# Tail of an attention and mixture-of-experts layer: own ranks added a tile ahead, last norm in two passes, rows read in four pieces

### Which function is being tuned?

```python
# y: 8 rows of each token, one from each chosen expert; w: its 8 weights
routed = sum(w[:, k, None] * y[:, k] for k in range(8))
x = layer_norm(ALPHA * x + shared + routed, ln2_g, ln2_b)

def layer_norm(x, g, b):
    mu = jnp.mean(x, axis=-1, keepdims=True)
    var = jnp.mean(jnp.square(x - mu), axis=-1, keepdims=True)
    return (x - mu) * lax.rsqrt(var + LN_EPS) * g + b
```

### Which lines change?

The read of a tile is cut into four pieces: ranks 0 to 2, 5 and 6, 3 and 4, and 7. VectorE's multiply-adds of its own ranks become a function, called for tile 1 ahead of the sum of tile 0, for tile 2 ahead of the sum of tile 1, and for tile 3 right ahead of its own sum. A tile is normed right after it is summed: `(v - mean) * g` in one pass, which doesn't need the root, then `v * rstd + b` in two half passes. GpSimd keeps only the root. Each half of a tile is stored by a DMA of its own.

```diff
-PIECES = ((5, 8), (0, 3), (3, 5))
+PIECES = ((0, 3), (5, 7), (3, 5), (7, 8))
@@ SyncE
             for t in range(QT):
-                sp.wait_ge(out_made, t + 1)
-                sp.dma_start(out[0, t * P:(t + 1) * P, :], mT_nat(t)).then_inc(out_stored, 16)
-            sp.wait_ge(out_stored, 16 * QT)
+                for h in range(2):
+                    cols = slice(h * 512, (h + 1) * 512)
+                    sp.wait_ge(out_made, 2 * t + h + 1)
+                    sp.dma_start(out[0, t * P:(t + 1) * P, cols], mT_nat(t)[:, cols]).then_inc(out_stored, 16)
+            sp.wait_ge(out_stored, 16 * 2 * QT)
@@ TensorE
-                    pe.wait_ge(parts_in[t][1 if k < PIECES[1][1] else 2], 16)
+                    pe.wait_ge(parts_in[t][0 if k < PIECES[0][1] else 2], 16)
@@ VectorE
+            def own_ranks(t):
+                v = mT_nat(t)
+                for k in DVE_RANKS:
+                    dve.wait_ge(parts_in[t][1 if k < PIECES[1][1] else 3], 16)
+                    link(nc.vector.scalar_tensor_tensor(v, parts[:, t % 3, k, :], w8[:, t, k:k + 1], v, ALU.mult,
+                                                        ALU.add))
+
             def total(t):
                 v, m = mT_nat(t), mv[:, 4 * (t % 2):4 * (t % 2) + 2]
                 bank = G_BANK if t % 2 == 0 else X_BANK
-                dve.wait_ge(parts_in[t][0], 16)
-                for k in DVE_RANKS:
-                    link(nc.vector.scalar_tensor_tensor(v, parts[:, t % 3, k, :], w8[:, t, k:k + 1], v, ALU.mult,
-                                                        ALU.add))
                 dve.wait_ge(sum_done, t + 1)
@@
             def scale(t):
                 v, m = mT_nat(t), mv[:, 4 * (t % 2):4 * (t % 2) + 2]
+                link(nc.vector.scalar_tensor_tensor(v, v, m[:, 0:1], ln[:, 0, :], ALU.subtract, ALU.mult))
                 dve.wait_ge(rstd_made, QT + t + 1)
-                link(nc.vector.tensor_scalar(v, v, m[:, 0:1], m[:, 1:2], ALU.subtract, ALU.mult))
-                nc.vector.tensor_tensor(v, v, ln[:, 0, :], ALU.mult).then_inc(scaled, 1)
+                for h in range(2):
+                    cols = slice(h * 512, (h + 1) * 512)
+                    nc.vector.scalar_tensor_tensor(v[:, cols], v[:, cols], m[:, 1:2], ln[:, 1, cols], ALU.mult, ALU.add)\
+                        .then_inc(out_made, 1)
 
             dve.wait_ge(ln2_in, 32)
-            total(0)
-            for t in range(1, QT):
+            own_ranks(0)
+            for t in range(QT):
+                if t + 1 < QT - 1:
+                    own_ranks(t + 1)
+                if t == QT - 1:
+                    own_ranks(t)
                 total(t)
-                scale(t - 1)
-            scale(QT - 1)
+                scale(t)
@@ GpSimd
-            for t in range(QT + 1):
-                if t < QT:
-                    root(mv[:, 4 * (t % 2) + 1:4 * (t % 2) + 2], var_made, QT + t + 1, rstd_made)
-                if t >= 1:
-                    pool.wait_ge(scaled, t)
-                    nc.gpsimd.tensor_tensor(mT_nat(t - 1), mT_nat(t - 1), ln[:, 1, :], ALU.add).then_inc(out_made, 1)
+            for t in range(QT):
+                root(mv[:, 4 * (t % 2) + 1:4 * (t % 2) + 2], var_made, QT + t + 1, rstd_made)
```

### What does the profiler show before the change?

The page is one execution under the profiler, slowest core; times in us unless marked ns, Lnnn a source line. Parts: engine busy times, 40 slices in busy tenths (PEclk is TensorE's granted clock), DMA queues, the critical chain, the costliest instruction groups (busy, mean ns, idle before and its releaser), DMA issues.

```text
span 1393.2 us, 15961 instructions
## 1 busy us (share of the span) xinstructions
PE 1314.4 (94%) x6084; PEld 975.8 (70%) x6084; DVE 897.9 (64%) x1167; ACT 709.3 (51%) x863; POOL 399.3 (29%) x266
## 2 busy tenths in 40 slices
PE   7999999999989999988999999999999999999864
PEld 4989886666656776444588777877777777787721
DVE  4001116655665656564398888888888888888848
ACT  4232323333323221011288888887888888887710
POOL 3232312211232343007333323222222222233204
PEclk9999999999989999987999999999999999999978
DMA  4732201211111251531399999999999999999594
GB/s 154 258 105 75 69 20 58 75 39 38 57 38 58 74 198 38 220 113 39 126 382 386 371 377 368 374 371 365 366 368 369 368 369 371 370 368 373 221 380 170
DMA packets 66972, 311.36 MB, mean 223 GB/s; under 512 B 17661, under 2 KB 17789, under 8 KB 40401
## 3 DMA queue, kind: packets, MB, share of 16 engines
q1 hardware_dynamic: 47408, 276.64, 54.0%
q0 software_dynamic: 19488, 33.70, 6.4%
HBM read 305.74 MB, written 42.01 MB: 250 GB/s over the span
## 4 chain that ended last, share of the span: by engine, by line
PE 67%; DMA 22%; ACT 4%; DVE 4%; issue 2%; POOL 0%; POOLq 0%; SPq 0%; DVEq 0%; ACTq 0%
DMA raw<-in_w_gu 20%; PE PS L651 18%; PE PS L895 8%; PE PS L845 4%; PE PS L848 4%; PE PS L759 4%; PE PS L842 4%; PE PS L707 4%; ACT w_hi_e L1113 3%; PE PS L777 3%; PE PS L730 3%; PE PS L827 2%; PE PS L718 2%; PE PS L680 2%; PE PS L679 2%
## 5 line engine op out<-in xcount | busy, mean ns | idle before, releaser
L1430 DVE TENSOR_TENSOR w_lo_e<-raw,w_hi_e 128x2048 fp32r<-128x2048 f32 x192 | 433.8, 2282 | 3.2 <-ACT w_hi_e L1113 3.0
L1113 ACT ACTIVATE w_hi_e<-raw 128x2048 fp32r<-128x2048 f32 x192 | 368.4, 1919 | 111.1 <-DMA raw<-in_w_gu 72.1
L1646 POOL DMA_INDIRECT y_d<-y_slots,tab x64 | 113.7, 1777 | 426.6 <-PE PS L914 283.5
L1600 POOL TENSOR_TENSOR w_lo<-ring,w_hi 128x1024 fp32r<-128x1024 f32 x54 | 128.4, 2378 | 327.2 <-ACT w_hi L1020 327.2
L1273 DVE CUSTOM_DVE_ANT_0 region<-PS,region 128x128 f32<-128x128 f32 (+1 forms) x64 | 30.6, 478 | 183.0 <-PE PS L707 181.0
L845 PE MATMUL PS<-w_hi_e,xs_lo 128*128 128x512 f32 x512 | 144.5, 404 | 0.0
L842 PE MATMUL PS<-w_hi_e,xs_hi 128*128 128x512 f32 x512 | 143.7, 402 | 0.0
L848 PE MATMUL PS<-w_lo_e,xs_hi 128*128 128x512 f32 x512 | 138.7, 393 | 0.0
L1064 ACT ACTIVATE region<-region,nmax 128x128 f32<-128x128 f32 (+3 forms) x80 | 43.6, 545 | 150.1 <-DVE nmax L1273 149.8
L845 PEld LDWEIGHTS PS<-w_hi_e,xs_lo 128*128 128x128 f32 x512 | 91.6, 188 | 33.3 <-DVE xs_lo L1456 15.9
L848 PEld LDWEIGHTS PS<-w_lo_e,xs_hi 128*128 128x128 f32 x512 | 96.1, 188 | 22.3
(11 more groups left out here) (182 smaller groups left out, 2179.6 us busy)
## 6 DMA issues: line engine op xcount, KB each, us to landing
raw<-in_w_gu SPq DMA_DIRECT2D x128, 1024.0 KB, 11.4
raw<-in_w_down_e SPq DMA_DIRECT2D x64, 1024.0 KB, 10.8
ring<-in_w_merge SPq DMA_DIRECT2D x32, 640.0 KB, 3.9
parts<-y_d SPq DMA_DIRECT2D x8, 1536.0 KB, 16.0
ring<-in_w_proj SPq DMA_DIRECT2D x22, 512.0 KB, 3.7
region<-in_w_out SPq DMA_DIRECT2D x1, 4096.0 KB, 14.3
parts<-y_d SPq DMA_DIRECT2D x4, 1024.0 KB, 19.5
bias_d<-bias_rows SPq DMA_DIRECT2D x3, 1280.0 KB, 10.9
```

Source lines behind the costliest of these rows:

```text
L1113: nc.scalar.activation(w_hi_e[b][:, lo:hi], raw[b][:, lo:hi], ACT.Copy).then_inc(made, 1)
L1430: nc.vector.tensor_tensor(w_lo_e[b][:, lo:hi], raw[b][:, lo:hi], w_hi_e[b][:, lo:hi].bitcast(F32), ALU.subtract).then_inc(made, 1)
L1600: nc.gpsimd.tensor_tensor(wl, w, wh.bitcast(F32), ALU.subtract).then_inc(w_lo_made, 1)
L1646: pool.indirect_dma_start(y_d, bass.IndirectOffsetOnAxis(ap=rows, axis=0), y_slots[:, b, :], None, bounds_check=last_row, oob_is_err=False ...
```

### How fast was the old version?

| | us |
|---|---|
| median of 3 runs | 1394.51 (1391.6 to 1395.8) |
| profiled execution, its own time | 1394.89 |
| its span in the trace | 1393.2 |
| first read of rows (`parts`) issued | 1326.27 |
| TensorE's first matmul of the tail begins | 1336.34 |
| its last one begins | 1375.4 |
| last bias add of GpSimd | 1387.82 to 1390.16 |

### Did it help?

New time over old: 0.9957, so close to no change.

| kernel | median us | runs |
|---|---|---|
| before | 1395.0 (1391.6 to 1397.45) | 7 |
| changed | 1388.24 (1386.88 to 1391.72) | 7 |

The ratio is 0.9957 with a 95% interval of 0.9944 to 0.997: 0.43% faster. The profiled execution took 1386.88 us, its span is 1385.3 us.

A forecast was written before the change was run, and what follows sets the result against it. VectorE alone was to set the end after tile 2 landed at 1358.6: its work to 1380.9, 0.6 us of waits and a 3.0 us store gave 1384.5, 8.7 less; taking 8.3, it forecast 1386.2 us, range 1382.5 to 1390.0.

The forecast's parts named there:

- GpSimd's bias adds are gone: GpSimd's bias adds: the last sets the last store; beside the others VectorE's three multiply-adds take 5.88 us, 3.92 without.
- a root beside a pass costs VectorE's pass nothing: GpSimd's root beside VectorE's multiply: no cost; opposing case 2.0 us on each of four tiles, 1394.5; slower given 0.02.
- 0.6 us for all such waits: VectorE's run to the end: 0.6 us added for waits on roots and semaphores.
- 22.3: VectorE from tile 2's landing: 1.3 us for rank 7, 17.1 for three tiles, 3.9 for tile 3's ranks, reaching 1380.9.
- tile 2 would have landed 32.3 us after the first read: Reads of rows: tile 2 landed at about 1358.6 in the kernel before, and that order of landings stays.
- the 8.7 us of the sum: Whole kernel: the summed terms give 1384.5 against 1393.2 us, 8.7 us less.
- The 8.3 that was put on record: Whole kernel: gain of 8.3 us taken in place of 8.7, for a forecast of 1386.2 us.
- TensorE's earlier start doesn't matter: TensorE in the changed kernel: begins about 4 us earlier and is no limit; VectorE alone sets the end.

### Why was the prediction right?

The forecast was 1386.2 us and a gain of 8.3; 1388.24 and a ratio of 0.9957 were measured, 6.0 us by the ratio, and 6.2 by the tail of the traces.

**Main cause: GpSimd's bias adds are gone.** It was predicted, and one run shows it. With the new norm alone, order and pieces as before, the tail fell from 66.9 to 60.8 us, and with the new order and pieces too it was 60.7 (ratios 0.9965 and 0.9957, with intervals that overlap). With the new order and pieces alone, GpSimd's adds kept, the ratio was 0.9991 (0.9982 to 1.0001). The sum, from rows of the kernel before: three VectorE stretches on the path stood beside a bias add. They are the multiply-adds of tiles 2 and 3, 5.88 and 5.89 us instead of 3.92, and the last pass of tile 3's norm, 3.24 instead of 1.23; that is 5.9 us. The last bias add ended 2.4 us after VectorE (1390.16 against 1387.74). VectorE pays four times 0.66 us for the new norm (2.64 instead of 1.98 from its start to the next instruction), 2.6 in all. 5.9 + 2.4 - 2.6 = 5.7 us; the run with the new norm alone had its last compute instruction 63.89 - 58.13 = 5.8 us earlier. Its stores were cut in halves as well, which is 0.4 us of its 6.1 at most.

**That a root beside a pass costs VectorE's pass nothing** was right (the pass took 1.27 us), but it isn't free for the root. Alone the root takes 0.55 us, beside the norm's first pass 1.52, and VectorE then waits 0.51 us for it in each norm. The forecast had 0.6 us for all such waits; from rank 7 of tile 2 to VectorE's end it took 23.7 us (1358.48 to 1382.17) where 22.3 and those 0.6 were counted. 0.8 us of the miss lie here.

**That tile 2 would have landed 32.3 us after the first read** is the step that missed; rank 7 could be added after 33.9. The forecast took the time from the kernel before and let it stand for the changed one. For the kernel before it was right to 0.1 us (all of tile 2 had landed after 32.2), in part by luck: it was counted back from the moment when the DMA ran empty as if only reads had passed, though the 0.52 MB of tile 0's store, issued at 1365.36, were under way in the same stretch (1.3 us at 413 GB/s). In the changed kernel fifteen of the 16 landing signals of rank 7, taken as one from each DMA engine, had come by 32.6 us, and the last one came at 33.8. A load of instructions (one packet of 16 KB, 1.09 us) passed the DMA at 30.2 us, where it had come at 33.3, after tile 2, in the kernel before. All six traces agree on this order of events; that the load is the cause is not shown by a run of its own. With the stores held back until all reads had landed it was 33.7, so the stores are 0.2 us of it at most. 1.6 us of the miss lie here, and 1.6 + 0.8 is 2.4 of the 2.5 us by which the 6.2 fell short of the 8.7 us of the sum. The 8.3 that was put on record had been rounded down from the 8.7 without a reason given.

**That TensorE's earlier start doesn't matter** was right for the changed kernel, where VectorE doesn't wait for TensorE, and there is more to it than the forecast saw: the new pieces cost about as much as the new order brings. With the new norm in both, order and three pieces of before gave a tail of 60.8 us, the new order with those three pieces 58.5, the new order with the four new pieces 60.7. The order earns 2.3 us by filling VectorE's wait of 11.5 us for TensorE's first sum with the ranks of tile 1; reading rank 7 last then makes it wait for reads instead (14.4 us in all) and loses 2.2. Up to VectorE's end the three are 58.1, 55.9 and 57.6 us, so the order earns 2.2 and the pieces lose 1.7; the rest is the last store, one DMA engine of which was 0.6 us late in the changed kernel. These are differences between single traces. The timed runs can't resolve them; the waits named in the rows can: tile 1's sum is added 35.2 us after the first read with four pieces and 30.7 with three, of which the late DMA engine makes 1.2, and TensorE's later start gives 2.8 of the 4.5 us back.

The slowing of both engines follows a rule of the Trainium skill (SBUF — State Buffer, section "Who interferes with whom"): a VectorE instruction with two inputs in SBUF contends with a GpSimd instruction that reads SBUF, and the one that was issued first holds the ports while the other is blocked. The traces agree, and show both sides of it. At 1361.85 in the kernel before the first multiply-add begins 0.17 us ahead of the bias add and takes its usual 1.28 us, and the add takes 3.32 us, 0.98 more than its 2.34. The second multiply-add then takes 3.25 us, 1.97 more than its 1.28. An addition with one input in PSUM took 1.21 us beside an add of 2.36, so neither was held. Two inputs are not needed in every case: the pass of before that scales by mean and root (TENSOR_SCALAR, one tensor read, 0.81 us) held a bias add that began 0.16 us after it to 2.84 us.

### What carries over to other kernels?

Work handed to GpSimd to relieve VectorE is not free where VectorE reads two tensors from SBUF beside it: here 2.3 us of GpSimd's add cost VectorE 2.0 us, while taking the bias into VectorE's own pass cost 0.7. When a wait has been removed, look for what the engine waits for next: an order that fills the wait for one engine is worth little if the data of that filling is read last. A read has landed when the slowest DMA engine has signalled it, 1.2 us behind the others here, so take landings from signals rather than from bytes; and cut and order pieces for the engine that sets the end.

### What did the runs show of the hardware?

- GpSimd's power of 128x1 elements took 0.55 us with VectorE idle, 1.05 when begun just after a TENSOR_SCALAR of 0.81 us, and 1.52 to 1.54 just after a SCALAR_TENSOR_TENSOR of 1.28 us: in each it ended 0.4 us after its neighbour.
- The same bias add took 2.34 us with VectorE idle, 2.36 beside an addition from PSUM, 2.84 beside a TENSOR_SCALAR, and 3.32 beside multiply-adds.
- Reads of 4.19 MB a tile ran at 403 GB/s over the 33.7 us ahead of tile 2's last rank. The 16 DMA engines signal a piece one by one: mostly within 0.9 us of each other, and with one engine 0.8 to 1.3 us behind the others from the piece on during which a 16 KB load of instructions passed.
